# Decoder trunk on one core: expert slot table by one-hot products, and a rearranged joint of expert and gate stages

**Trace summary.** One profiled execution on the slowest core, in us unless ns is written; L12 is line 12 of the kernel. 1 busy time (PEld: TensorE's weight loads), 2 busy tenths in 40 slices (PEclk: granted clock), 3 DMA queues, 4 the chain that ended last, 5 costly groups with the idle time before them and its releaser, 6 DMA issues.

```text
span 1135.7 us, 13523 instructions
## 1 busy us (share of the span) xinstructions
PE 1020.3 (90%) x4782; PEld 741.3 (65%) x4782; DVE 694.9 (61%) x1111; ACT 506.2 (45%) x727; POOL 311.8 (27%) x496
## 2 busy tenths in 40 slices
PE   7999999987998998688999959999999899997997
PEld 4555555544776766656777727887777777755885
DVE  0222222245778777774676548888887888864563
ACT  1332323234333334253221237887877788761111
POOL 0123333341739994100011021222222232210000
PEclk9999999997999999899999969999999999998999
DMA  9000000001000002772001867999999999664521
GB/s 352 31 24 23 24 24 5 5 5 20 16 23 1 1 2 69 193 215 93 38 19 38 295 220 245 362 374 366 359 351 354 349 365 370 268 262 184 189 89 56
DMA packets 72172, 178.28 MB, mean 157 GB/s; under 512 B 22707, under 2 KB 30966, under 8 KB 72086
## 3 DMA queue, kind: packets, MB, share of 16 engines
q1 hardware_dynamic: 55376, 155.47, 38.3%
q0 software_dynamic: 9776, 16.94, 4.0%
q10 hardware_dynamic: 6950, 4.98, 1.7%
HBM read 162.46 MB, written 31.07 MB: 170 GB/s over the span
## 4 chain that ended last, share of the span: by engine, by line
PE 34%; DMA 13%; DVE 6%; ACT 3%; issue 3%; POOL 1%; ACTq 0%; SPq 0%; POOLq 0%; DVEq 0%
DMA R<-in_w_dram 7%; PE PS L1887 4%; PE PS L1889 4%; PE PS L1888 4%; PE PS L2142 3%; PE PS L2144 3%; PE PS L2143 3%; DMA RQKV<-in_w_dram 3%; PE PS L1613 2%; PE PS L1614 2%; PE PS L1615 2%; PE PS L1882 1%; PE PS L1582 1%; DMA y_scratch<-R,sm 1%; DVE R_r L1822 1%
## 5 line engine op out<-in xcount | busy, mean ns | idle before, releaser
L460 PE MATMUL PS<-R 128*128 128x480 f32 x336 | 138.9, 566 | 0.0
L1757 POOL DMA_INDIRECT y_scratch<-R,sm x32 | 49.4, 1543 | 233.0 <-ACT R L1774 225.0
L460 PEld LDWEIGHTS PS<-R 128*128 128x128 f32 x336 | 62.7, 190 | 65.8 <-issue 65.8
L747 ACT ACTIVATE R<-PS,small 128x128 f32<-128x128 f32 (+7 forms) x64 | 47.4, 740 | 113.6 <-DVE small L765 102.2
L817 PE MATMUL PS<-RQKV 96*128 96x512 f32 (+3 forms) x192 | 74.5, 498 | 2.1 <-PEq L80 2.1
L842 PE MATMUL PS<-RQKV,R 128*128 128x128 f32 x576 | 75.2, 276 | 1.2 <-DVE R L793 1.2
L1889 PE MATMUL PS<-R_r 128*128 128x512 f32 x192 | 75.7, 394 | 0.0
L1889 PE MATMUL PS<-RQKV_r,R_r 128*128 128x512 f32 x192 | 75.1, 391 | 0.0
L842 PEld LDWEIGHTS PS<-RQKV,R 128*128 128x128 f32 x576 | 69.6, 192 | 1.5 <-issue 1.4
L190 POOL TENSOR_TENSOR R<-R,small 128x768 f32<-128x768 f32 x15 | 27.1, 1809 | 150.1 <-DVE R L399 149.5
L1888 PE MATMUL PS<-RQKV_r 128*128 128x512 f32 x168 | 65.6, 391 | 0.0
(11 more groups left out here) (429 smaller groups left out, 2512.6 us busy)
## 6 DMA issues: line engine op xcount, KB each, us to landing
RQKV<-in_w_dram SPq DMA_DIRECT2D x84, 512.0 KB, 7.2
R<-in_w_dram SPq DMA_DIRECT2D x44, 512.0 KB, 6.6
RQKV<-in_w_dram SPq DMA_DIRECT2D x21, 1024.0 KB, 14.8
R<-in_w_dram SPq DMA_DIRECT2D x11, 1024.0 KB, 15.2
R<-in_x_dram SPq DMA_DIRECT2D x16, 512.0 KB, 6.0
RQKV<-y_scratch SPq DMA_DIRECT2D x16, 512.0 KB, 5.7
R<-in_w_in_dram SPq DMA_DIRECT2D x8, 720.0 KB, 10.9
R<-in_w_out_dram SPq DMA_DIRECT2D x4, 1024.0 KB, 8.3
```

Of the source, the lines that this page charges most:

```text
L460: last = pe.matmul(zp[c], xT[t % 2][:, k * P:(k + 1) * P], win[:, k, c * ZC:(c + 1) * ZC], start=k == 0, stop=k == KD - 1)
L1757: pool.indirect_dma_start(y_d, bass.IndirectOffsetOnAxis(ap=to_[:, e - 2:e - 1], axis=0), yb[e % 2], None, bounds_check=2 * S - 1, oob_is_ ...
```

**Old kernel.**

| | before |
|---|---|
| median of 3 runs | 1139.77 us (1136.9 to 1141.89) |
| profiled execution | 1137.45 us, its span 1135.7 us |
| busy, whole span | PE 90%, PEld 65%, DVE 61%, ACT 45%, POOL 27% |
| TensorE waiting for the residual addition (L1613 <- DVE R L1515) | 10.8 us, 7 waits, longest 2.8 us |
| TensorE waiting for the reloaded slot list (L1684) | 9.6 us, 1 wait |
| TensorE waiting for the first tile of h in the gate stage (L2134) | 7.1 us, 1 wait |
| after the last gate product (ends 1127.7 us) | DVE 1.24, ACT 1.06, DVE 1.24, DVE 1.23 us, then the store |
| granted TensorE clock, 640 to 680 us and 1020 to 1040 us | 0.74 and 0.74 |
| granted TensorE clock, 700 to 1000 us where looked at | 1.00 |
| share of the 16 DMA engines in use, 720 to 760 us | 0.99 and 1.01 |

**Task.**

```python
def hierarchical_moe(h, w_rg, b_rg, w_rexp, b_rexp, w1, w3, w2):
    ...
    g_logits = (xf @ w_rg + b_rg).astype(jnp.float32)
    g_sel = jnp.argmax(g_logits, axis=-1)
    ...
    top_v, top_i = lax.top_k(e_in, TOP_K)
    e_w = jax.nn.softmax(top_v, axis=-1) * g_w[:, None]
    e_idx = g_sel[:, None].astype(jnp.int32) * EXPERTS_PER_GROUP + top_i.astype(jnp.int32)
    ...
        hb = jax.nn.silu(xb @ w1[e]) * (xb @ w3[e])
        return hb @ w2[e]
    ...

def reference(...):
    ...
        h = h + mix @ w_out[i]
        h = h + hierarchical_moe(rms_norm(h, ln2[i]), w_rg[i], b_rg[i], w_rexp[i], b_rexp[i],
                                 w1[i], w3[i], w2[i])
        h = h + jax.nn.sigmoid(h @ w_pg[i] + b_pg[i]) * (p[i] @ w_ple[i])
```

**Patch.** The token table no longer comes back from HBM. `route` keeps, for each of the two choices, a mask of experts times (token number - 2048); `place` makes a 128x128 one-hot of the slot of each token; a product of the two (`slot_tokens`) puts each token number at its slot, and VectorE adds the tiles up. The scatters to the list in HBM remain, for the loop of overfull experts, and only SyncE waits for them, after the experts. At the joint, the down product of expert 30 moves ahead of the second half of the up product of expert 31, the table of overfull experts is worked out later on VectorE, the register load of their number goes ahead of the wait for the scatters of y, and ScalarE splits two more parts of w_pg early. In the gate stage the first tile's addition and turn go in halves of 512 columns, and so do the last tile's product, gate and store.

```diff
+        slot_row = R1[:, 11296:11424]
+        tok_sum = R1[:, 11424:11456]
+        tokneg = R1[:, 11456:11472].rearrange("p (c t) -> p c t", c=2)
+        rank2 = R1[:, 11472:11474]
+        onehot = [sgv[:, 256 + c * P:256 + (c + 1) * P] for c in range(2)]
+        tokmask = small[:, 1072:1200].rearrange("p (u c e) -> p u c e", u=2, c=2)
...
+            pool.iota(slot_row, pattern=[[1, P]], base=0, channel_multiplier=0, allow_small_or_imprecise_dtypes=True)
+            pool.iota(tokneg, pattern=[[S, 2], [P, NT]], base=-2 * S, channel_multiplier=1, allow_small_or_imprecise_dtypes=True)
+            pool.memset(tok_sum, float(2 * S))
...
-            pool.wait_ge(s["dtok_stored"], 16 * 2 * NT)
...
-            act.wait_ge(s["dtok_stored"], 16 * 2 * NT)
-            act.dma_start(tokrow[0:E, :], tok_d.rearrange("(e s) o -> e (s o)", e=E)[:, 0:P]).then_inc(s["dtok_loaded"], 16)
             high_w13(act, 0, 1)
...
                 b = 7 if t < NT - 1 else 0
+                if t >= 1:
+                    lk(dve.tensor_tensor(tok_sum, tok_sum, PS[:, 7, 64:64 + E], ALU.add))
                 dve.tensor_tensor(lg[:, 0:EG], PS[:, b, 0:EG], rbias[:, 0:EG], ALU.add)
...
                 link(dve, "dmask", dve.tensor_tensor(mm, o1, o2, ALU.add))
+                for c, m in enumerate((o1, o2)):
+                    dve.tensor_scalar(tokmask[:, t % 2, c, :], m, tokneg[:, c, t:t + 1], None, ALU.mult)
 
             def place(t):
 
                 dve.wait_ge(s["drank_psum"], t + 1)
+                link(dve, "dmsum", dve.tensor_tensor(msum, msum, mm, ALU.add))
                 lk(dve.tensor_tensor(rk_, PS[:, 2, 256:256 + E], e_base, ALU.add))
                 dve.tensor_tensor(o1, o1, rk_, ALU.mult)
                 lk(dve.tensor_tensor(o2, o2, rk_, ALU.mult))
                 dve.tensor_reduce(slots_f[:, t, 0:1], o1, AX.X, ALU.add)
                 lk(dve.tensor_reduce(slots_f[:, t, 1:2], o2, AX.X, ALU.add))
+                lk(dve.scalar_tensor_tensor(rank2, i12, float(-S), slots_f[:, t, :], ALU.mult, ALU.add))
+                if t >= 1:
+                    dve.wait_ge(s["dtok_psum"], t)
+                dve.tensor_scalar(onehot[0], slot_row, rank2[:, 0:1], None, ALU.is_equal)
+                dve.tensor_scalar(onehot[1], slot_row, rank2[:, 1:2], None, ALU.is_equal).then_inc(s["donehot"], 1)
                 dve.tensor_copy(dest[:, t, :], slots_f[:, t, :]).then_inc(s["ddest"], 1)
-                link(dve, "dmsum", dve.tensor_tensor(msum, msum, mm, ALU.add))
...
-            dve.wait_ge(s["dtok_tr"], 1)
-            lk(dve.tensor_copy(idf, PS[:, 0, 64:64 + E]))
+            dve.wait_ge(s["dtok_psum"], NT)
+            lk(dve.tensor_tensor(idf, tok_sum, PS[:, 0, 64:64 + E], ALU.add))
...
+            def slot_tokens(t):
+
+                pe.wait_ge(s["donehot"], t + 1)
+                for c in range(2):
+                    last = pe.matmul(PS[:, 7 if t < NT - 1 else 0, 64:64 + E], onehot[c], tokmask[:, t % 2, c, :],
+                                     start=c == 0, stop=c == 1)
+                last.then_inc(s["dtok_psum"], 1)
...
                     if t == 1:
                         pe.wait_ge(s["dwr_loaded"], 64)
+                    if 2 <= t < NT:
+                        slot_tokens(t - 2)
+                    if t == NT:
+                        ranks(NT - 2)
+                        slot_tokens(NT - 2)
                     logits(t - 1)
...
                 if t == NT:
-                    ranks(NT - 2)
                     embed(1)
                     ranks(NT - 1)
             embed(2)
-            pe.wait_ge(s["ddest"], NT)
+            slot_tokens(NT - 1)
             pe.wait_ge(s["dmsum"], NT)
             pe.matmul(PS[:, 7, 128:128 + E], ones, msum, start=True, stop=True)
-            pe.wait_ge(s["dtok_loaded"], 16)
-            pe.transpose(PS[:, 0, 64:64 + E], tokrow[0:E, :], ident[0:E, 0:E]).then_inc(s["dtok_tr"], 1)
             embed(3)
...
             y_out(E - 1)
+            high_wpg(act, 2)
+            high_wpg(act, 3)
             for t in range(4):
                 act.wait_ge(s["fple_psum"], t + 1)
                 act.activation(ple_t[t].rearrange("p (b n) -> p b n", b=2), PS[:, (2, 0)[t % 2]:(2, 0)[t % 2] + 2, :], ACT.Copy).then_inc(s["fple"], 1)
-                for k in (2 * t + 2, 2 * t + 3):
+                for k in (2 * t + 4, 2 * t + 5):
...
-                if e == E - 2:
-                    table_counts()
+            table_counts()
             table()
...
                 up(e, 0)
                 if e + 1 < E:
                     flip_x(e + 1)
+                if e == E - 1:
+                    down(e - 1)
                 up(e, 1)
-                if e >= 1:
+                if 1 <= e < E - 1:
                     down(e - 1)
...
             sp.wait_ge(s["etab"], 1)
+            number = sp.value_load(tab[0:1, 0:1], min_val=0, max_val=OVER)
             sp.wait_ge(s["ey_stored"], 16 * E)
-            few(sp, step)
+            sp.wait_ge(s["dtok_stored"], 16 * 2 * NT)
+            few(sp, number, step)
...
+            for b in range(2):
+                c = slice(b * 512, (b + 1) * 512)
+                sp.wait_ge(s["fout"], NT + b)
+                sp.dma_start(out[(NT - 1) * P:NT * P, c], outb[(NT - 1) % 2][:, c]).then_inc(s["fstored%d" % ((NT - 1) % 2)], 16)
...
+            def add_half(b):
+                c = slice(b * 512, (b + 1) * 512)
+                link(dve, "fh1", dve.scalar_tensor_tensor(h[:, 0, c], y1[0][:, c], wts[:, 0, 0:1], h[:, 0, c], ALU.mult, ALU.add))
+                dve.scalar_tensor_tensor(h[:, 0, c], y2[0][:, c], wts[:, 0, 1:2], h[:, 0, c], ALU.mult, ALU.add).then_inc(s["fh"], 1)
+
+            def turned_half(b):
+                c = slice(b * 512, (b + 1) * 512)
+                dve.wait_ge(s["fhT_hi"], b + 1)
+                dve.tensor_tensor(hT_lo[0][:, c], PS[:, b, :], hT_hi[0][:, c].bitcast(fp32), ALU.subtract).then_inc(s["fhT"], 1)
+
+            def finish_half(b):
+                t, u, c = NT - 1, (NT - 1) % 2, slice(b * 512, (b + 1) * 512)
+                dve.wait_ge(s["fgate_psum"], NT + b)
+                dve.wait_ge(s["fprod"], NT - 2)
+                dve.tensor_tensor(gate[u][:, c], PS[:, 2 + 2 * u + b, :], bpg[:, c], ALU.add).then_inc(s["fgate"], 1)
+                dve.wait_ge(s["fsig"], NT + b)
+                link(dve, "fprod", dve.tensor_tensor(gate[u][:, c], gate[u][:, c], ple_t[t - NT // 2][:, c], ALU.mult))
+                dve.wait_ge(s["fstored%d" % u], 16 * (t // 2))
+                dve.tensor_tensor(outb[u][:, c], gate[u][:, c], h[:, t, c], ALU.add).then_inc(s["fout"], 1)
...
-            add_y(0)
-            turned(0)
+            dve.wait_ge(s["fy_loaded0"], 32)
+            add_half(0)
+            add_half(1)
+            turned_half(0)
+            turned_half(1)
             add_y(1)
...
+            turn_half(0)
+            turn_half(1)
+            for t in range(NT - 1):
+                pe.wait_ge(s["fhT"], t + 1 + (t > 0))
...
+            for b in range(2):
+                for k in range(KD):
+                    last = product_bank(2 + 2 * u, hT_hi[u], hT_lo[u], k, b)
                 last.then_inc(s["fgate_psum"], 1)
```

More of the change, by code:

```diff
@@ L1260, in trunk_kernel @@
         idf, idg = small[:, 1040:1072], t2(E)
-        tokrow = small[:, 1072:1200]
+        slot_row = R1[:, 11296:11424]
[4 more added lines that the diff above has]
+        tokmask = small[:, 1072:1200].rearrange("p (u c e) -> p u c e", u=2, c=2)
         tab = small[:, 1200:1232].bitcast(i32)
@@ L1267, in trunk_kernel @@
             "mix_ss", "mix_rms", "mixn", "mix_tr", "mixT", "h0_psum", "h_psum", "h0", "h", "h_ss", "h_rms", "ln2b_loaded", "ple_stored0", "ple_stored1", "hn",
-            "xf_stored0", "xf_stored1", "hn_tr", "hnT", "lg_psum", "lg", "mask", "rank_psum", "dest", "tok_stored", "tok_loaded", "tok_tr", "pT_stored",
+            "xf_stored0", "xf_stored1", "hn_tr", "hnT", "lg_psum", "lg", "mask", "rank_psum", "dest", "tok_stored", "onehot", "tok_psum", "pT_stored",
             "idx", "gexp", "pool", "dve", "msum", "zero"), "d")
@@ L1338, in d_sp @@
             sp.wait_ge(s["didx"], 1)
+            sp.wait_ge(s["dtok_zero"], 16)
             load_w2(sp, 2)
@@ L1786, in e_act @@
                     x_high(e + 1)
+                if e == E - 1:
+                    y_out(e - 1)
                 act.wait_ge(s["eup_psum"], 2 * e + 2)
@@ L1945, in trunk_kernel, with few @@
         ox, oyb = xg[0], yb[0]
-        def few(eng, step):
-            number = eng.value_load(tab[0:1, 0:1], min_val=0, max_val=OVER)
+        def few(eng, number, step):
             with eng.If(number > 0):
@@ L1998, in o_pool @@
             pool.wait_ge(s["fple_psum"], 4)
-            few(pool, step)
+            number = pool.value_load(tab[0:1, 0:1], min_val=0, max_val=OVER)
+            few(pool, number, step)
         def o_act(act):
@@ L2052, in load_y @@
                 if t >= 2:
-                    sp.wait_ge(s["fh"], t - 1)
```

(94 more changed lines are left out.)

**Outcome.** New time over old: 1.0051, so slower.

The kernel became slower, not faster: 1146.68 us median of 20 runs (1139.77 to 1150.65) against 1139.94 us of 20 runs before, ratio 1.0051 with a 95% interval of 1.0032 to 1.0070. The interval lies above 1, so the loss is clear of the noise, though small. The profiled execution took 1142.49 us, its span is 1140.7 us.

What follows compares the result with a forecast made beforehand. Three stretches were taken to bound it: VectorE's router chain, the slot-list chain to the experts, the serial scatters at the joint. From 1139.8 us, 1 - 7.3 - 2.4, about 9 us less: 1131.0 us, range 1123 to 1137.

Steps and rivals of the forecast that it cites:

- What sets the pace before: Router stage: VectorE's chain sets the pace; TensorE's next output product waits for the residual addition, 10.8 us over 7 waits.
- Slot product and wait for the one-hots: Router tile, ahead of the logits: four more passes cost about 0.43 us, waiting for the one-hots 0.2 us.
- Three small VectorE operations: Router tile, ahead of the residual addition: three added operations cost about 0.2 us each.
- The count of it, 7 us in all: Router stage: 1.2 us lost per tile over six tiles, 7 us given back.
- The way from router to first expert: Between router and experts: first expert's turn comes only about 6 us earlier against the router's end, gather queuing behind scatters.
- The joint, 7.3 us won: Joint of experts and gate: early down product, early register load and halves together save 7.3 us.
- Halves: Joint: the stretch from the arrival of y to the first gate product falls from 7.0 to about 3.7 us.
- The early register load: Joint: loading the register before the wait saves about 2 of the 2.57 us of issue.
- The early down product: Joint: expert 30's scatter starts 2.7 us sooner; some lost to weight loads, so 2 us saved.
- The end, 2.4 us won: End of the gate stage: four operations in row, 4.8 us, become half as long, saving 2.4 us.
- The strongest way to the other side: One-hots late in every tile, TensorE stalling 2.5 us per tile, scatter of y no sooner: about 1143 us; slower given 0.06.

**Why the prediction was wrong.**

The prediction was 1131.0 us, 9 us faster; the kernel took 1146.7, 7 us slower.

**The main cause** is the place of the slot product (the product of one-hots and masks that puts each token number at its slot). The change puts it on TensorE between the output products and the logits, and the one-hots that it needs are made by VectorE late in the same tile. So what had run side by side in a tile (VectorE's place step beside TensorE's output products and logits) became one chain: subtraction for the next mix, copy of the turned hn, place step and one-hots, slot product, logits, routing, residual addition, next output product. With the slot table alone, without the changes at the joint and in the gate stage, the kernel took 1151.6 us, 11.8 more than before, and its tiles stood 18.9 us apart against 16.7. With the three small VectorE operations moved behind the residual addition the kernel took 1141.7 us and a tile 18.5. With the slot product moved as well, behind the start of a later tile's output product, and the rank product of tile 6 back behind the last logits, with the table, its one-hots and all products kept, the tiles stood 17.0 us apart and the kernel took 1128.2 us, 18.5 less than the change as it is and 13.6 of them by this last move.

Step by step:

- *What sets the pace before.* Said to be VectorE's chain ahead of the residual addition, on which TensorE waits. Right, and the reason why a delay ahead of the logits shows in full.
- *Slot product and wait for the one-hots, 0.43 and 0.2 us per tile.* This is the step that failed. The product took 0.47 us, as said. The wait was put at 0.2 us without a row for it and measured 1.1 us in five tiles and 2.6 us ahead of the last logits. The trace of the kernel before had most of it (TensorE, then VectorE):

```profile
618.52 1.87 PE L1582 MATMUL PS<-R,RQKV 128*128 128x36 f32 x16
```

```profile
615.72 1.23 DVE L1453 TENSOR_TENSOR RQKV_r<-PS,RQKV_r 128x1024 fp32r<-128x1024 f32 x1 [3.25 <-ACT RQKV_r L1371]
616.86 1.22 DVE L1505 COPY RQKV<-PS 128x1024 f32<-128x1024 f32 x1
...
618.85 0.17 DVE L1491 CAST small<-sm 128x2 uint32<-128x2 f32 x1
```

  VectorE does the subtraction for the next mix (L1453), then the copy of the turned hn (L1505), then the place step, whose last slot operation (L1491) ends at 619.02, 0.5 us after the logits product has started. From the start of the copy to the end of the one-hots the change takes 2.9 us (611.09 to 613.99 in its trace); put behind the copy at 616.86, the one-hots end at 619.8, an estimate of 1.2 us past the moment at which the logits started. Moving only this product within the loop took the tile from 18.5 to 17.0 us. That the subtraction is what holds the copy back is read from these rows; no run moved it.
- *Three small VectorE operations, 0.6 us per tile.* Measured 0.4: with them behind the addition the tile fell from 18.9 to 18.5 us.
- *The count of it, 7 us in all.* With the slot table alone, the way from the first logits product to the last rank product grew by 14.3 us. Seven were forecast. Of the rest, about 5 us are the longer wait over the tiles, and 2.2 us lie at the end of the stage, where the rank and place steps of tile 6 and their slot product were put ahead of the last logits (24.2 us from the logits of tile 6 to the last rank product against 22.1 before); they were not in the sum.
- *The granted clock.* It was left out of the forecast. In the profiled execution of the change the clock was 0.88 over 551 to 636 us against 1.00 before, two tiles took 20.1 us, and the stage lost 18.7 us instead of the 14.3 with the table alone. The rows show where: behind the gap ahead of the slot product TensorE falls to its lower level (1.2 instead of 2.4 GHz) for some microseconds, in some tiles and not in others. The same stretch of the same work, first in the change as a whole, then with the table alone (clock is the third figure from the right):

```profile
550.00:555.00 5.00, 3.90 (x23) 3.04 (x21) 3.95 (x12) 1.23 (x5) 0.00 (x0) 1.00 0.00 0
555.00:560.00 5.00, 5.00 (x23) 4.61 (x23) 1.86 (x12) 0.96 (x4) 2.05 (x2) 0.55 0.01 0
560.00:565.00 5.00, 5.00 (x19) 4.00 (x18) 4.18 (x16) 1.24 (x3) 0.00 (x0) 0.77 0.00 0
```

```profile
550.00:555.00 5.00, 3.88 (x23) 3.04 (x21) 3.94 (x12) 1.56 (x5) 0.00 (x0) 1.00 0.00 0
555.00:560.00 5.00, 5.00 (x33) 4.25 (x32) 2.52 (x17) 0.96 (x4) 2.06 (x2) 1.00 0.01 0
560.00:565.00 5.00, 3.27 (x15) 2.67 (x15) 4.54 (x14) 1.45 (x3) 0.00 (x0) 1.00 0.00 0
```

  Both have the same 1.1 us gap; one is slowed behind it and one is not. Over 551 to 636 us the clock was 1.00 in the three kernels without a wait ahead of the logits (the kernel before, the joint and gate changes alone, the slot product moved) and 0.88, 0.96, 0.92 and 0.96 in four with it (the change, the table alone, VectorE's small operations moved, the scatters of the list left out). The Trainium skill, "TensorE: Matmul & The Clock Gate", section "A second HAM failure mode: psum-queue depth-cycling", tells of a bf16 kernel in which frequent short idles between groups of products make the clock go up and down; the traces agree in so far as the clock in this stretch falls only where the extra gap stands. The idle of about 1.3 us a tile ahead of the next output product, which the kernel before has too, came with a clock of 1.00. Why one tile falls and the next does not is open.
- *The way from router to first expert, 6 us won.* Measured 5.2 in the change and 5.1 with the table alone. The reason given for not winning more, that the gather queues behind the scatters, holds for 1.6 us at most: without any scatter the gather still took 7.13 us instead of 8.72, while it took 5.41 us in the kernel with the joint and gate changes alone, whose list still goes through HBM. What makes up the rest was not isolated; in the change the gather falls into a stretch in which the DMA engines are busy (share 1.00 over 677 to 693 us, but 0.57 without the scatters).
- *The joint, 7.3 us won.* Measured 4.6 in the change, and 3.3 with the joint alone. Halves took the way from the arrival of y to the first gate product from 7.0 to 4.2 us, as good as forecast (3.7). The early register load gave 1.0 of the 2 us forecast: from the last scatter's arrival to the first reload 3.5 us before, 2.5 after. The early down product gave 0.6 us of 2 in the change and nothing with the joint alone (from the copy of expert 29's output to the arrival of the last scatter 23.7 us before, 23.0 and 24.0 after): the output of expert 30 was ready, but its scatter is issued only when that of expert 29 has landed, after 8.2 us, so the wait went from the product to the scatter ahead of it. This term had next to nothing to win: the scatters of experts 29 and 30 were issued 9.1 us apart before (995.28 and 1004.35), and 9.0 (in the change) and 9.6 us (joint and gate changes alone) apart with the early product.
- *The end, 2.4 us won.* Measured 2.7 (from 1127.7 to 1135.7 us before, from 1135.4 to 1140.7 after).

In the profiled executions the miss is 13.7 us (8.7 less forecast, 5.0 more measured): the router stage lost 11.7 us more than the 7 forecast, the joint won 2.7 less, the other stretches nearly cancel.

The strongest way to the other side, late one-hots in every tile together with scatters of y that land no sooner, was named in the prediction, with a stall of 2.5 us per tile and 1143 us; it is in kind what happened, with a smaller stall and a clock loss on top.

The two halves of the change combine: 1.0118 for the table and 0.9944 for the joint give 1.006, the whole measured 1.005. These medians and ratios show no conflict between them. After repair of the order, the table may be worth about 2 us on top of the joint alone (1128.2 against 1130.2), which these runs do not resolve: their intervals overlap.

**What to carry to other kernels.**

When a new product is put on an engine in order, its cost is not its length but the moment at which its operands are ready: read in the trace when the other engine really begins the work, with everything that stands ahead of it in its stream, and put the product behind a point where the operands have long been there, even a whole tile later. In a loop paced by a chain of two engines, a gap of 1 us per turn ahead of the chain's next link cost its full length here, and in some executions clock on top. Taking a transfer off the chain pays only for what then remains: after the list no longer went through HBM, the gather behind it was the longest piece.

**What the runs showed of the hardware.**

A gap of 1.1 us in TensorE's work, once per 19 us, was followed in some tiles by 5 us at a granted clock of 0.55 and in others by none at all, with the same instructions. And small scatters issued shortly ahead of a gather on the same queue delayed it by 1.6 us at most (8.72 against 7.13 us, one profiled execution of each), though the last of such scatters took 8.69 us to land in the kernel before.
